# Norms of x issued further ahead, and the first block's ff2 tiles run in two halves of the weights

## The edit

The halo tile (-1) is loaded and normed second instead of last of the first five. The norms of tiles 5 to 15 stand earlier in the order of issue, so that tile 13 is normed during block 1, and tiles 14 and 15 after column groups 0 and 2 of block 2. Fewer filler matmuls (`warm`) stand at the start. The four ff2 tiles of block 0 take all eight PSUM banks: each runs over the first 16 slices (weight slots 0 to 3), then each over the other 16 (slots 6, 7, 4, 5) and is finished. In the other blocks nothing changes.

```diff
-        x_order = [2, 3, 0, 1, -1] + list(range(4, 16))
+        x_order = [2, -1, 3, 0, 1] + list(range(4, 16))
...
         x_load(2)
+        x_load(-1)
         x_load(3)
         LOAD(identf, identd)
-        for j in (0, 1, -1):
+        for j in (0, 1):
             x_load(j)
...
-        do([(warm, 6), (nrm, 2), (nrm, 3), (trn, 2), (warm, 6), (nrm, 0), (trn, 3), (warm, 8), (nrm, 1),
-            (pu, 0, 1), (pu, 1, 1), (trn, 0), (nrm, -1), (trn, 1), (trn, -1),
+        do([(warm, 6), (nrm, 2), (nrm, -1), (trn, 2), (warm, 3), (nrm, 3), (trn, -1), (warm, 4), (nrm, 0), (trn, 3), (warm, 8),
+            (nrm, 1), (pu, 0, 1), (pu, 1, 1), (trn, 0), (trn, 1),
             (pu, 0, 0), (pu, 1, 0), (pu, 2, 1), (pu, 2, 0), (pu, 3, 1), (pu, 3, 0), (pu, 4, 1), (nrm, 4), (pu, 4, 0),
-            (pu, 5, 1), (pu, 5, 0), (nrm, 5), (pu, 6, 1), (pu, 6, 0), (trn, 4), (nrm, 6), (pu, 7, 1), (pu, 7, 0), (trn, 5),
-            (pq, 0), (pu, 0, 2), (nrm, 7), (pu, 1, 2), (trn, 6), (pu, 2, 2), (nrm, 8), (pu, 3, 2), (pool_pump, 1), (pu, 4, 2),
-            (trn, 7), (nrm, 9), (pu, 5, 2), (pu, 6, 2), (pool_pump, 1), (pu, 7, 2), (nrm, 10),
-            (pu, 0, 3), (pool_pump, 1), (pu, 1, 3), (nrm, 11), (pu, 2, 3), (pu, 3, 3), (pool_pump, 1), (pu, 4, 3),
-            (nrm, 12), (pu, 5, 3), (pu, 6, 3), (pool_pump, 1), (pu, 7, 3), (pq, 1)])
+            (pu, 5, 1), (nrm, 5), (pu, 5, 0), (pu, 6, 1), (pu, 6, 0), (nrm, 6), (trn, 4), (pu, 7, 1), (pu, 7, 0), (nrm, 7), (trn, 5),
+            (pq, 0), (pu, 0, 2), (trn, 6), (nrm, 8), (pu, 1, 2), (pu, 2, 2), (nrm, 9), (pu, 3, 2), (trn, 7), (pool_pump, 1),
+            (pu, 4, 2), (nrm, 10), (pu, 5, 2), (pu, 6, 2), (pool_pump, 1), (nrm, 11), (pu, 7, 2),
+            (pu, 0, 3), (pool_pump, 1), (pu, 1, 3), (nrm, 12), (pu, 2, 3), (pu, 3, 3), (pool_pump, 1), (pu, 4, 3),
+            (nrm, 13), (pu, 5, 3), (pu, 6, 3), (pool_pump, 1), (pu, 7, 3), (pq, 1)])
...
-                if blk == 2 and cc in (0, 2, 4):
-                    x_norm(13 + cc // 2)
+                if blk == 2 and cc in (0, 2):
+                    x_norm(14 + cc // 2)
                 pool_pump(1)
...
+        def ff2_part(b, tl, n0, n1):
+            for hh in range(2):
+                for n in range(n0, n1):
+                    c, fl = (0, 1, 2, 3, 6, 7, 4, 5)[n // 4], n % 4
+                    i = 4 * FF1_ORDER.index(c) + fl
+                    MM(ps[:, b + hh, :], h1(i)[:, tl * 128:(tl + 1) * 128], ff2(4 * c + fl)[:, hh * 512:(hh + 1) * 512], n == 0, n == 31)
+
+        def ff2_end(b, j):
             res = xres[j % 2]
             LOAD(res, out[128 * j:128 * (j + 1), :], reads=[("outh", j)])
+            resid_b(halves(b), resid_a(b, gb3, 0, hT[j // 4][:, 0, :], "act"), res, j)
+
+        def ff2_tile(j):
             b = banks(2)
-            if j == 0:
-                order = [(hh, 4 * c + fl) for c in (0, 1, 2, 3, 6, 7, 4, 5) for hh in range(2) for fl in range(4)]
-            else:
-                order = [(hh, FF1_ORDER[i // 4] * 4 + i % 4) for hh in range(2) for i in range(32)]
...
+            ff2_part(b, j % 4, 0, 32)
+            ff2_end(b, j)
+
+        def ff2_block0():
+
+            bs = [banks(2) for _ in range(4)]
+            for tl in range(4):
+                ff2_part(bs[tl], tl, 0, 16)
+            for tl in range(4):
+                ff2_part(bs[tl], tl, 16, 32)
+                ff2_end(bs[tl], tl)
...
+            if blk == 0:
+                ff2_block0()
+                continue
```

More of the change, by code:

```diff
@@ L842, in ff1_group @@
             ACT(h1(i), ps[:, b, :], AF.Square)
-        def ff2_tile(j):
-            tl = j % 4
+        def ff2_part(b, tl, n0, n1):
[5 more added lines that the diff above has]
+        def ff2_end(b, j):
             res = xres[j % 2]
             LOAD(res, out[128 * j:128 * (j + 1), :], reads=[("outh", j)])
+            resid_b(halves(b), resid_a(b, gb3, 0, hT[j // 4][:, 0, :], "act"), res, j)
+        def ff2_tile(j):
             b = banks(2)
-            if j == 0:
-                order = [(hh, 4 * c + fl) for c in (0, 1, 2, 3, 6, 7, 4, 5) for hh in range(2) for fl in range(4)]
-            else:
-                order = [(hh, FF1_ORDER[i // 4] * 4 + i % 4) for hh in range(2) for i in range(32)]
[L853 to L858, removed]
+            ff2_part(b, j % 4, 0, 32)
[7 more added lines that the diff above has]
+                ff2_end(bs[tl], tl)
         def ff2_last(j):
```

## What the kernel has to compute

```python
u = rms_norm(h, mix_pre_g)
proj = u @ w_in                      # 1024 -> 5120: conv a and gate, pool, two gates
u_glu, p = proj[..., :2048], proj[..., 2048:3072]
gates = sigmoid(proj[..., 3072:])
g_conv, g_pool = split(gates, 2)
y_conv = conformer_conv_branch(u_glu, ...)   # GLU, causal depthwise conv of 31, layer norm, swish, @ w_conv_out
y_pool = pooling_branch(p, ...)              # trailing means of 2, 4, 8, 16 minus the token, group linear, @ w_pool_out
merged = g_conv * y_conv + g_pool * y_pool
h = h + rms_norm(merged @ w_o, mix_post_g)
v = rms_norm(h, mlp_pre_g)
v = square(relu(v @ w_ff1)) @ w_ff2          # 1024 -> 4096 -> 1024
h = h + rms_norm(v, mlp_post_g)
```

## Where the time went without the edit

| what | value |
|---|---|
| time, median of 3 runs | 1008.78 us (1008.4 to 1033.1) |
| profiled execution: time, span of the slowest core | 1008.58 us, 1007.0 us |
| spans of the 8 cores | 999.1 to 1007.0 us |
| granted TensorE clock, mean of a core | 0.982 to 0.990 |
| TensorE busy (PE) | 966.3 us, 96% |
| VectorE busy (DVE) | 422.9 us, 42% |
| ScalarE busy (ACT) | 296.5 us, 29% |
| chain that ended last, by engine | PE 88%, DMA 6%, DVE 2%, issue 2%, ACT 1% |

### Its profile

The page is one execution under the profiler, slowest core; times in us unless marked ns, Lnnn a source line. Parts: engine busy times, 40 slices in busy tenths (PEclk is TensorE's granted clock), DMA queues, the critical chain, the costliest instruction groups (busy, mean ns, idle before and its releaser), DMA issues.

```text
span 1007.0 us, 14308 instructions; the slowest of 8 cores (999.1 to 1007.0 us)
## 1 busy us (share of the span) xinstructions
PE 966.3 (96%) x5104; PEld 494.4 (49%) x5104; DVE 422.9 (42%) x693; ACT 296.5 (29%) x563; POOL 62.5 (6%) x112
## 2 busy tenths in 40 slices
PE   6976999999999999999999997999999999999996
PEld 3742666767644554444444442444444444444444
DVE  4476863254364113466667640234321442234222
ACT  3652222333213442233334531123211331123211
POOL 1001001000100000121213100000000000000000
PEclk9998999999999999999999997999999999999998
DMA  9659636997990002649898995220012101120021
GB/s 172 198 127 140 109 45 129 144 169 126 157 172 7 1 19 66 105 136 173 174 205 154 207 188 94 84 84 1 1 42 84 43 1 43 55 71 2 1 84 62
DMA packets 73399, 97.51 MB, mean 97 GB/s; under 512 B 26705, under 2 KB 53585, under 8 KB 72178
## 3 DMA queue, kind: packets, MB, share of 16 engines
q0 software_dynamic: 32416, 46.14, 31.5%
q1 hardware_dynamic: 40914, 50.46, 17.0%
HBM read 120.90 MB, written 16.84 MB: 137 GB/s over the span
## 4 chain that ended last, share of the span: by engine, by line
PE 88%; DMA 6%; DVE 2%; issue 2%; ACT 1%; SPq 0%; DVEq 0%; ACTq 0%; POOLq 0%; POOL 0%
PE ps L220 86%; DMA arena<-w_ff 3%; PE ps L223 2%; DMA arena<-arena 1%; DVE arena L250 1%; ACT arena L238 1%; DMA out<-arena 1%; DMA arena<-ident 1%; DVE arena L256 0%; DVE sm L401 0%; DVE arena L478 0%; DVE arena L241 0%; ACT sm L238 0%; SPq L259 0%; DVEq L159 0%
## 5 line engine op out<-in xcount | busy, mean ns | idle before, releaser
L220 PE MATMUL ps<-arena 128*128 128x512 bf16 (+4 forms) x4728 | 947.4, 363 | 28.2 <-DMA arena<-arena 13.9
L220 PEld LDWEIGHTS ps<-arena 128*128 128x128 bf16 (+1 forms) x4728 | 471.3, 104 | 492.3 <-issue 49.0
L238 ACT ACTIVATE arena<-ps 128x512 bf16<-128x512 f32 (+6 forms) x378 | 222.7, 598 | 640.5 <-PE ps L220 470.8
L246 DVE TENSOR_SCALAR ps<-ps 128x512 f32<-128x512 f32 x128 | 89.2, 699 | 111.4 <-PE ps L220 110.7
L241 DVE TENSOR_TENSOR ps<-ps,arena 128x512 f32<-128x512 f32 (+1 forms) x65 | 43.7, 689 | 189.9 <-ACT arena L238 189.4
L250 DVE SCALAR_TENSOR_TENSOR arena<-arena,ps 128x512 bf16<-128x512 f32 (+1 forms) x64 | 44.0, 687 | 140.0 <-ACT arena L238 111.9
L241 DVE TENSOR_TENSOR arena<-ps,arena 128x512 bf16<-128x512 f32 (+2 forms) x52 | 42.8, 833 | 72.2 <-ACT arena L238 52.6
L238 ACT ACTIVATE arena<-arena 128x1024 bf16<-128x1024 f32 (+1 forms) x33 | 34.8, 1053 | 41.6 <-DVE arena L250 35.7
L250 DVE SCALAR_TENSOR_TENSOR arena<-ps,sm,arena 128x512 f32<-128x512 f32 (+1 forms) x65 | 45.1, 737 | 2.7 <-DVE sm L401 2.6
L250 DVE SCALAR_TENSOR_TENSOR arena<-arena,sm 128x1024 bf16<-128x1024 f32 (+1 forms) x33 | 42.3, 1282 | 4.2 <-POOL sm L397 2.2
L241 DVE TENSOR_TENSOR arena<-arena 128x512 bf16<-128x512 f32 (+2 forms) x56 | 38.5, 691 | 12.9 <-ACT arena L238 8.7
(11 more groups left out here) (35 smaller groups left out, 82.4 us busy)
## 6 DMA issues: line engine op xcount, KB each, us to landing
arena<-xh SPq DMA_DIRECT2D x32, 512.0 KB, 7.5
arena<-w_ff POOLq DMA_DIRECT2D x16, 1024.0 KB, 28.4
out<-arena SPq DMA_DIRECT2D x31, 512.0 KB, 2.9
arena<-convw POOLq DMA_DIRECT2D x8, 1536.0 KB, 15.3
arena<-out SPq DMA_DIRECT2D x16, 512.0 KB, 3.9
arena<-w_in POOLq DMA_DIRECT2D x12, 512.0 KB, 11.7
arena<-w_in POOLq DMA_DIRECT2D x2, 2048.0 KB, 22.8
arena<-gb SPq DMA_DIRECT2D x4, 512.0 KB, 9.7
```

The lines of the kernel that those rows point to most:

```text
L220: kb.op("pe", lambda e: e.matmul(o, lhsT=l, rhs=r, start=start, stop=stop), [l, r], [o])
L238: kb.op("act", lambda e: e.activation(out=o, in_=i, func=func, **kw), rd, wr)
L246: kb.op("dve", lambda e: e.tensor_scalar(out=o, in0=a, scalar1=s1, scalar2=s2, op0=op0, **kw), rd, [o])
```

## Measured

Run time went down by 1.4%.

The changed kernel took 994.88 us (median of 4 runs, 992.8 to 1020.04); taken against the kernel before in the same session, the ratio is 0.9857, with a 95% interval of 0.9821 to 0.9893. On 1008.8 us that is 14.4 us less (10.8 to 18.0).

The account below looks back on a forecast made before the run. The matmul engine, busy 96% of the span, was taken as the bound, running dry at two places. 11 us from ff2 (6.5 + 4.6) and 8 from the front sum to 19 us, all on the path: 990 us, range 983 to 1000.

Parts of the forecast that it names:

- the first ff2 tiles: First ff2 tile: 6.5 us of weight waits and 4.6 us of slow matmuls vanish, so 11 us come back.
- the front: Input stage: earlier norms 11 and 15 and a shorter halo gap give 8 us after a discount.
- the halo norm's earlier place: Input stage, start: the halo norm sat behind two ScalarE evictions, stopping real matmuls until 24.38; gain 1 to 2 us.
- norm 11's: Input stage: issuing norm 11 ahead of one more pool task brings its transpose about 3 us forward.
- Norm 15: Input stage: norm 15 moves up by two column groups, 3.5 us.
- The collision with the gate load: Input stage: first gate load, released by transpose 14, will still collide with transpose 15; no size of its own.
- a discount: Front's 8 us stands after it, for the gate load collision and first x tiles arriving no sooner; no size given.
- the slow matmuls behind each wait: Input projection, blocks 2 and 3: some eight matmuls after each wait run slow, near 1.7 us lost each time.
- The strongest counter-case: Halo norm delays others, VectorE passes nothing on, gate loads slow transposes: front loses 13 us, ff2 gain eaten, 1011 us.

## Review

### Why the prediction was right in direction and place, and too large

- **What was forecast and what came.** The forecast was 990 us, 18.8 us less: 11 from the first ff2 tiles and 8 from the front, the input stage. The change gave 14.4 us (ratio 0.9857, 0.9821 to 0.9893). The main cause of the gain is two waits of the matmul engine cut down, one for ff2 weights and one for the last DMA transpose (transpose 15) ahead of block 3 of the input projection. Both parts are shown one by one: with the new ff2 order alone the kernel had a ratio of 0.9914, with the new order of norms alone 0.9914 too. What is missing is 4.4 us, and two terms of the sum were too large, one in each part.

- **The ff2 part: mechanism right, size taken from one core.** The forecast said that 128 matmuls over the first half of the weights, 27.6 us, outlast the arrival of the other half, so that waits and slow matmuls both vanish. They did: no core waits for an ff2 weight any more, the granted clock there is 1.00 where it had been 0.50, and from a wait common to all cores to the end it is 616.3 us in every core, where it had been 621.9 to 627.8. Eleven microseconds were read from core 5, which lost 11.5; the mean of the cores is 7.5, and the part alone gave 8.7 in time. This term was too large by 2 to 3.5 us: the slowest core of the profiled execution was slow partly because it had this stall at its worst, 13.7 us of low granted clock around it against 3.4 in most others.

- **The front: the step that failed.** The forecast let the halo norm's earlier place (1 to 2 us) and norm 11's (3 us) add up to a start of block 2 of the input projection (the third group of 512 tokens) that is 4 to 5 us earlier. Block 2 started at 61.6 us where it had been 62.1, on the mean of the eight cores: 0.5 us (five more profiled executions with the old or the new front put it at 0.4 to 1.9). The first long run of matmuls did start 1.7 us earlier (21.8 for 23.5), but in the new order VectorE does a norm operation of 1.28 us ahead of each of two copies of 0.68 us, which bring the transposed tiles 4 and 5 out of PSUM for block 1. The wait ahead of block 1 grew from 1.8 to 4.0 us, and block 1 started at 41.1 us, no earlier than before (40.5). The test: with nothing changed but these two copies put ahead of the two norms, that wait was 1.8 us on the mean, block 2 started at 57.8 us, 4.3 earlier than in the kernel before, and the kernel took 989.8 and 990.4 us. These are two runs, too few for an interval, but block 2 started earlier in each of the eight cores than in any core of the changed kernel. The forecast had put VectorE's passing nothing on into its worst case alone.

- **What held in the front.** Norm 15, two column groups earlier, brought its transpose forward by 5.2 us on the mean (from 77.4 to 72.3 us), more than the 3.5 put down for it, and the wait of 7.5 to 9.7 us ahead of block 3 fell to 6.8 and less. That is how the front still gave 5.7 us on top of the ff2 part (14.4 less 8.7), and 8.7 by itself.

- **The collision with the gate load: real, and without a number in the forecast.** The forecast took "a discount" because the first gate load "will still collide with transpose 15"; but its three terms, 3, 3.5 and 1 to 2 us, add to 7.5 to 8.5, and the sum has 8, so the discount had no size, unless it was set against the slow matmuls behind each wait, which the sum doesn't name. The collision is worth 7.8 us. With the gate load released by transpose 15 instead of 14, and nothing else, the changed kernel's ratio went from 0.9857 to 0.9780, transpose 15 took 3.1 to 3.2 us in all cores, and these lay between 979.9 and 985.6 us, where they had spread from 982.1 to 994.3. With the gate load put ahead of both transposes every core had the collision, and the time was that of the change (0.9861). But the kernel before paid it too: the same edit gained 7 us there and cut its wait of 8.85 us to 2.71 in the core read. Without the collision on either side the change gives about 15 us, give or take 3.5, where it gives 14.4 with it. So the collision is what the change left undone, and as far as these ratios tell not why it fell short.

- **Who loses the order.** The gate load goes out 3.6 us after transpose 14 is issued (3.1 us of transpose and half a microsecond to issue). Transpose 15 is issued two column groups of matmuls after transpose 14, before and after the change alike. In the kernel before that was 4.1 to 4.2 us in all cores, at a granted clock of 0.79 to 0.89 on the mean of 60 to 76 us; in the changed kernel it is 2.7 us in the three cores with a clock of 1.00, and 3.5 to 4.7 in the five others. Transpose 15 took 3.1 to 5.5 us in the three and 7.3 to 11.3 in the five, and the fronts ran from 365.8 to 378.0 us.

- **What the Trainium skill says of it.** "DMA: Bandwidth & Descriptors", section "Queues, rings and completion order", has each DMA engine take in turn the queues for which it has work, a packet at a time. The traces agree: while both were under way in the kernel before, the load's queue moved 915 packets and the transpose's 911 in 4 us, and the transpose took 9.2 us instead of 3.1.

- **The strongest counter-case.** It had the front lose 13 us, with the halo norm delaying others and VectorE passing nothing on. Half of it came true, the half on VectorE, and only up to block 1. The front as a whole was 7.1 us shorter on the mean, and none was later than the latest before (378.0 against 381.3 us).

- **What stays open.** The time alone can't say which of the two terms was short: each part is known to about 2.6 us, and the parts alone add to 17.4 us where together they gave 14.4, which may be no difference. The sizes above are those of the traces, of one execution of each kernel. That 990 us came with the copies first is in part luck, since the ff2 part is not the 11 us that the forecast had in it. In the profile with the norms alone the two cores with the latest fronts took 621.4 us from the common wait to the end and the others 622.8 to 625.3, so an earlier front may get more of the ff2 stall; it wasn't tried by itself. Nor was the kernel with the copies first and the gate load behind transpose 15.

### What to carry to other kernels

When a small DMA on the critical path and a large load are released by neighbouring events, look at the order of their issues in every core, and release the large one by the small one's landing: here this one word was worth 7 us in the kernel before and 7.8 after the change. When short operations are moved forward on an engine, see what they are now ahead of: two norms of 1.28 us ahead of two copies of 0.68 cost some 4 us. Don't take the size of a stall from the profiled core alone: it was 11.5 us there and 7.5 on the mean of eight, so split the traces at a wait common to all cores and read each. And to outlast a late set of weights, run several output tiles over the half that is there, as long as the sum banks suffice.

### What the runs showed of the hardware that was not expected

Transpose 15, a DMA transpose of 128 x 1024 bf16, takes 3.0 to 3.4 us with no gate load beside it, though a load of 512 KB follows it in its own queue. Beside two gate loads of 512 KB it took up to 11.6 us, and transpose 14, of the same shape, up to 13.2. In the changed kernel 0.9 us of lead saved it or nearly (3.1, 3.7 and 5.5 us in three cores), and 0.1 us did not (7.3). The transpose is 1056 packets, 0.26 MB in all, and while both are under way its queue and the load's move about as many packets each (911 and 915 in 4 us), the load's of twice the size.

The clock takes part in it. In core 0 a wait of 5.38 us ahead of block 2 was followed by a mean granted clock of 0.78 from 60 to 75 us, a mix of the two levels, 1.2 and 2.4 GHz; in core 3, with 2.92 us of wait, it was 1.00. Column groups at the lower level made norm 15 late in core 0, and the order of transpose and load was lost. The length of the wait isn't the whole of it, since cores 1 and 6 had 0.89 after 2.90 and 2.87 us; what else decides wasn't tried.

Behind the common wait (366 to 378 us) the eight cores of the changed kernel agree within 0.1 us over 616 us of work, with no ff2 weight waited for; all the difference among them, 12.2 us, lies ahead of it.
